# A decoder block in fp32 halves on one core: another order of work for the helpers of TensorE in block 1

**Profiler page.** The page is one execution under the profiler, slowest core; times in us unless marked ns, Lnnn a source line. Parts: engine busy times, 40 slices in busy tenths (PEclk is TensorE's granted clock), DMA queues, the critical chain, the costliest instruction groups (busy, mean ns, idle before and its releaser), DMA issues.

```text
span 2800.1 us, 35091 instructions
## 1 busy us (share of the span) xinstructions
PE 2763.9 (99%) x13208; PEld 2258.3 (81%) x13208; DVE 1899.8 (68%) x2657; ACT 1364.5 (49%) x2195; POOL 188.7 (7%) x130
## 2 busy tenths in 40 slices
PE   8999999899999999999999999999999999999998
PEld 7888777678888888888777788888888888888887
DVE  7888565674866667678766524988245866666787
ACT  7333466423645544444455414887123655544452
POOL 0233212100000000000123200000000000000000
PEclk9999999999999999999999999999999999999999
DMA  4333432333344465532311121212123443384442
GB/s 158 106 110 101 166 106 98 129 105 143 127 150 158 151 258 206 183 111 88 136 59 56 46 60 53 61 53 60 46 68 136 147 153 152 135 328 160 155 136 72
DMA packets 99184, 344.71 MB, mean 123 GB/s; under 512 B 10832, under 2 KB 10960, under 8 KB 92752
## 3 DMA queue, kind: packets, MB, share of 16 engines
q1 hardware_dynamic: 97728, 337.83, 34.8%
q10 hardware_dynamic: 1296, 4.72, 0.6%
HBM read 246.04 MB, written 96.47 MB: 122 GB/s over the span
## 4 chain that ended last, share of the span: by engine, by line
PE 79%; DVE 2%; issue 1%; ACT 1%; DMA 1%; POOLq 0%; POOL 0%; SPq 0%; DVEq 0%; ACTq 0%
PE ps L475 20%; PE pa L3348 11%; PE ps L3348 11%; PE ps L3377 9%; PE pa L3377 8%; PE ps L2968 7%; PE pa L475 4%; PE ps L3395 3%; PE ps L3263 2%; PE pa L3088 1%; PE pa L3133 1%; PE pa L3099 1%; DMA k_rraw<-hff 1%; PE ps L3019 0%; PE pa L3059 0%
## 5 line engine op out<-in xcount | busy, mean ns | idle before, releaser
L465 DVE TENSOR_TENSOR w_lo<-w_raw,w_hi 128x1024 fp32r<-128x1024 f32 (+1 forms) x110 | 137.3, 1248 | 252.2 <-ACT w_hi L459 252.2
L459 ACT ACTIVATE w_hi<-w_raw 128x1024 fp32r<-128x1024 f32 (+1 forms) x110 | 112.4, 1023 | 294.0 <-PE ps L475 166.4
L1555 ACT ACTIVATE krh<-k_rraw 128x512 fp32r<-128x512 f32 x192 | 121.1, 631 | 233.0 <-PE ps L3377 113.1
L2490 DVE TENSOR_TENSOR krl<-k_rraw,krh 128x512 fp32r<-128x512 f32 x192 | 132.6, 691 | 133.7 <-ACT krh L1555 133.5
L475 PE MATMUL ps<-a_hi,w_hi 128*128 128x512 f32 x688 | 212.1, 390 | 0.0
L475 PE MATMUL ps<-a_lo,w_hi 128*128 128x512 f32 x688 | 212.0, 389 | 0.0
L475 PE MATMUL ps<-a_hi,w_lo 128*128 128x512 f32 x688 | 212.0, 389 | 0.0
L3348 PE MATMUL pa<-xh,fwh 128*128 128x512 f32 x448 | 174.6, 390 | 0.0
L3348 PE MATMUL ps<-xl,fwh 128*128 128x512 f32 x448 | 174.5, 389 | 0.0
L3348 PE MATMUL pa<-xl,fwh 128*128 128x512 f32 x448 | 174.5, 389 | 0.0
L3348 PE MATMUL pa<-xh,fwl 128*128 128x512 f32 x448 | 174.5, 389 | 0.0
(11 more groups left out here) (441 smaller groups left out, 6726.1 us busy)
## 6 DMA issues: line engine op xcount, KB each, us to landing
k_rraw<-hff SPq DMA_DIRECT2D x224, 256.0 KB, 2.8
w_raw<-wstream SPq DMA_DIRECT2D x110, 512.0 KB, 3.6
hff<-hbuf SPq DMA_DIRECT2D x32, 1024.0 KB, 3.8
wA<-wff SPq DMA_DIRECT2D x16, 2048.0 KB, 8.8
hff<-hbuf SPq DMA_DIRECT2D x32, 768.0 KB, 3.2
w_raw<-wff SPq DMA_DIRECT2D x32, 512.0 KB, 4.3
f_raw<-wff SPq DMA_DIRECT2D x32, 512.0 KB, 4.5
proj<-res SPq DMA_DIRECT2D x24, 512.0 KB, 5.4
```

What stands on the lines that cost most here:

```text
L459: nc.scalar.activation(w_hi[:, slot, 0:n], w_raw[:, slot, 0:n], ACT.Copy).then_inc(s_whi, 1)
L465: nc.vector.tensor_tensor(w_lo[:, slot, 0:n], w_raw[:, slot, 0:n], w_hi[:, slot, 0:n].bitcast(F32), ALU.subtract).then_inc(s_wlo, 1)
L1555: nc.scalar.activation(k_r[e % 4][0][:], k_rraw[:, r % 4], ACT.Copy).then_inc(sem("s_khi"), 1)
L2490: nc.vector.tensor_tensor(k_r[e % 4][1][:], k_rraw[:, r % 4], k_r[e % 4][0][:].bitcast(F32), ALU.subtract).then_inc(sem("s_klo"), 1)
```

**Starting point.**

- time: 2802.91 us median of 3 (2800.89 to 2803.94)
- profiled execution: 2801.92 us, span 2800.1 us
- busy share: PE, PE loads, DVE, ACT, POOL: 99%, 81%, 68%, 49%, 7%
- granted clock over the span: 0.997
- PE waits for gate eviction, once, ahead of the first pair: 2.4 us
- waits near there: ACT for the broadcast, DVE for w_hi: 6.9 us, 6.1 us
- PE waits for a mixed tile at the pool output (L3263): 1.6 us
- PE waits for sm in attention: 2.0 us, longest 1.8 us (at 492 us)
- PE waits in the last pair; for w_lo near 617 us: 0.8 us; 0.9 us
- granted clock 490 to 500 us; 515 to 525 us: 0.83; 0.84

**Reference program.**

```python
u = _rmsnorm(h, norm_mix_g[l])
z = jnp.einsum('bsd,dn->bsn', u, w_in[l])
q, k, v, pz, ga, gp = jnp.split(z, offs, axis=-1)
a = _attention_branch(q, k, v).astype(dt)    # 12 heads of 64; windows dilated by 1, 4, 16; softmax over the 3 groups
p = _pool_branch(pz, w_pool_grp[l], pool_scale[l]).astype(dt)   # trailing means of 2, 4, 8, 16 tokens, a map per group, a scale
merged = (jax.nn.sigmoid(ga) * jnp.einsum('bsc,cd->bsd', a, w_att_out[l])
          + jax.nn.sigmoid(gp) * jnp.einsum('bsc,cd->bsd', p, w_pool_out[l]))
h = h + jnp.einsum('bsd,de->bse', merged, w_out[l])
```

**Modification.** What is computed stays, and the kinds of instructions that do it. ScalarE and VectorE get other lists around the first pair, in the attention steps and in the mixing; GpSimd's windows stay, but VectorE and ScalarE take up two of their tiles two steps earlier. Two weight loads are issued ahead of the pool loads. The tanh of a unit moves from the step after it to the fourth step after it (its store waits for it), the low half of the weights from the first to the third. TensorE swaps two products of the last pair, waits on one gate less for unit 3, and places its four spreads later.

```diff
@@ -55,7 +55,7 @@
 N_PROJ = len(P_UNITS) // 2
-LAST_ORDER = (1, 4, 5, 6, 0, 2, 3)
+LAST_ORDER = (1, 4, 5, 0, 6, 2, 3)
 PREFILL = 24
@@ -123,7 +123,7 @@
 T_END.update({U_PO[n]: T_PO[n] + 1 for n in range(KT)})
-SPREAD_AT = {(2, 3): 0, (3, 0): 1, (3, 3): 2, (4, 0): 3}
+SPREAD_AT = {(3, 0): 0, (3, 3): 1, (4, 0): 2, (4, 3): 3}
 
@@ -439,8 +439,8 @@
 
-        PHI_STEPS = {10: 0, 18: 1, 26: 2, 34: 3, 44: 4, 48: 5}
-        PLO_STEPS = {11: 0, 19: 1, 27: 2, 35: 3, 45: 4, 49: 5}
+        PHI_STEPS = {10: 0, 18: 1, 26: 2, 34: 3, 42: 4, 46: 5}
+        PLO_STEPS = {11: 0, 19: 1, 27: 2, 35: 3, 43: 4, 47: 5}
         LASTP = N_PROJ - 1
@@ -624,7 +624,7 @@
 
-                sp.wait_ge(sem("s_gtanh"), m + 1)
+                sp.wait_ge(sem("s_gtanh"), {0: 2, 1: 1}.get(m, m + 1))
                 sp.dma_start(gates[m], gate_at(m)).then_inc(sem(f"s_gst{m % 2}"), 16)
@@ -679,7 +679,7 @@
             proj_load(0)
-            for m in range(2):
+            for m in (1, 0):
                 gate_store(m)
@@ -698,13 +698,16 @@
                 v_load(p)
+            load_unit(sp, 6, 0)
             for t in range(2):
...
             proj_store(LASTP)
+            load_unit(sp, 7, 1)
             for t in range(2, 4):
...
             for m in range(N_START, N_GATE):
-                load_unit(sp, m + 2, m % 2)
+                if m >= 6:
+                    load_unit(sp, m + 2, m % 2)
                 gate_store(m)
@@ -835,6 +838,10 @@
 
+        def done_before(s, n):
+
+            return unit_at(1, s - n) if s >= n else None
+
         def next_operand(s, at):
@@ -954,7 +961,7 @@
 
-                act.wait_ge(sem("s_gev"), m + 1)
+                act.wait_ge(sem("s_gev"), {0: 2, 1: 1}.get(m, m + 1))
                 nc.scalar.activation(gate_at(m), gate_at(m), ACT.Tanh, scale=0.5).then_inc(sem("s_gtanh"), 1)
@@ -1018,7 +1025,7 @@
                 elif p == 0:
-                    act.wait_ge(sem("s_prod1"), 7 * LASTP + 4)
+                    act.wait_ge(sem("s_prod1"), 7 * LASTP + 5)
                 else:
@@ -1030,23 +1037,24 @@
                     scaled_input(k)
+                split_hi(act, 3, 1, 1, 2)
+                scaled_input(4)
+                t_hi(T1)
+                for k in range(5, KT):
+                    scaled_input(k)
                 copy_rb(0)
-                split_hi(act, 3, 1, 1, 2)
-                t_hi(T1)
-                for k in range(4, KT):
-                    scaled_input(k)
-                gate_tanh(0)
-                gate_tanh(1)
+                for m in (1, 0):
+                    gate_tanh(m)
                 proj_hi(0, 0)
                 proj_hi(0, 1)
-                gate_tanh(2)
                 t_hi(T3)
                 t_hi(T2)
+                proj_hi(0, 2)
+                proj_hi(0, 3)
                 act.wait_ge(sem("s_gst0"), 16)
...
                 t_hi(T4)
-                proj_hi(0, 2)
-                proj_hi(0, 3)
+                gate_tanh(2)
                 gate_tanh(3)
@@ -1063,7 +1071,7 @@
                 proj_copy(i, 4, 1)
-                proj_copy(i, 0, 4)
+                proj_copy(i, 0, 3)
                 split_hi(act, N_START, 0, N_START // 2, None)
@@ -1125,13 +1133,8 @@
                     p, q = divmod(s, STEPS_PER_PAIR)
-                    done = unit_at(1, s - 1) if s else None
                     if p + 1 < N_PAIR1 and V_STEP[1] <= q < V_STEP[1] + VB[1]:
                         v_out(VB[1] * (p + 1) + q - V_STEP[1])
-                    if done is not None:
-                        unit_hi(done)
-                    if s in PHI_STEPS:
-                        pool_hi(PHI_STEPS[s])
                     if 2 <= s < NS1 + 2:
@@ -1139,10 +1142,14 @@
                             o_out((s - 7) // 4)
+                    if s in PHI_STEPS:
+                        pool_hi(PHI_STEPS[s])
                     if next_operand(s, OP_STEP):
                         first_operand_hi(*next_operand(s, OP_STEP))
-                    if done is not None:
-                        gate_tanh(done)
+                    if done_before(s, 1) is not None:
+                        unit_hi(done_before(s, 1))
+                    if done_before(s, 4) is not None:
+                        gate_tanh(done_before(s, 4))
                 unit_hi(N_GATE - 1)
@@ -1359,19 +1366,21 @@
 
-            for n in range(3):
-                row_out(n)
+            row_out(0)
             mixed_hi(0)
-            for n in range(3, 6):
-                row_out(n)
+            row_out(1)
+            row_out(2)
             mixed_hi(1)
-            row_exp(0)
-            row_exp(1)
+            row_out(3)
             mixed_hi(2)
-            row_exp(2)
             unit_split(U_PO[0])
-            for i in range(3, 6):
-                mixed_hi(i)
+            mixed_hi(3)
+            row_out(4)
+            mixed_hi(4)
+            for g in range(3):
+                row_exp(g)
+            mixed_hi(5)
+            row_out(5)
             for n in range(1, 6):
@@ -1812,10 +1821,11 @@
 
-            def rms(n):
+            def rms(n, between):
 
...
                 nc.vector.tensor_scalar(ms[:], pa[:, 0, 0:8], 1.0 / D, EPS, ALU.mult, ALU.add).then_inc(sem("s_ms"), 1)
+                between()
                 dve.wait_ge(sem("s_rstd"), 1)
@@ -1920,9 +1930,10 @@
                     dve.wait_ge(s_outA, 1)
-                    dve.wait_ge(sem("s_rb"), 1)
                 else:
                     dve.wait_ge(s_mm, m + 1)
+                if m < 2:
+                    dve.wait_ge(sem("s_rb"), 1)
                 if 6 <= m < 14:
@@ -2010,18 +2021,17 @@
                 split_lo(dve, 2, 0, 1)
-                rms(0)
+                rms(0, lambda: t_sum(T1))
                 split_lo(dve, 3, 1, 2)
+                t_lo(T1)
+                gate_out(1)
                 gate_out(0)
-                t_sum(T1)
-                gate_out(1)
+                t_sum(T3)
                 proj_sum(0, 0)
-                t_lo(T1)
-                gate_out(2)
-                t_sum(T3)
-                t_sum(T2)
                 proj_lo(0, 0)
                 proj_lo(0, 1)
+                t_sum(T2)
+                gate_out(2)
                 t_sum(T4)
@@ -2057,10 +2067,11 @@
                 proj_p75(i, 3 * i + 2)
-                proj_u2(i, 4)
+                proj_u2(i, 3)
                 proj_out_tile(i, 1, 1, p_p7)
+                split_lo(dve, N_START, 0, None)
+                dve.wait_ge(sem("s_prod1"), 7 * i + 5)
                 proj_out_tile(i, 1, 0, proj_bank(i, 3))
-                split_lo(dve, N_START, 0, None)
                 first_operand_lo(0, 0)
@@ -2089,14 +2100,14 @@
                 for s in range(END1):
-                    done = unit_at(1, s - 1) if s else None
-                    if done is not None:
-                        split_lo(dve, done + 2, done % 2, done + 1)
                     if s < NS1:
...
                         add_max(2 * s + 1)
-                    if done is not None:
-                        gate_out(done)
+                    if done_before(s, 1) is not None:
+                        gate_out(done_before(s, 1))
+                    if done_before(s, 3) is not None:
+                        m = done_before(s, 3)
+                        split_lo(dve, m + 2, m % 2, m + 1)
                     if next_operand(s, OP_STEP + 1):
@@ -2265,29 +2276,31 @@
 
+            mixed_lo(0)
             dve.wait_ge(sem("s_rowc"), 3)
             link(nc.vector.tensor_tensor(mmin[:], mrow[0][:], mrow[1][:], ALU.min))
+            mixed_lo(1)
             link(nc.vector.tensor_tensor(mmin[:], mmin[:], mrow[2][:], ALU.min))
-            mixed_lo(0)
-            for g in range(3):
+            mixed_lo(2)
+            nc.vector.tensor_tensor(mrow[0][:], mrow[0][:], mmin[:], ALU.subtract).then_inc(sem("s_rowd"), 1)
+            unit_split(U_PO[0])
+            mixed_lo(3)
+            for g in (1, 2):
                 nc.vector.tensor_tensor(mrow[g][:], mrow[g][:], mmin[:], ALU.subtract).then_inc(sem("s_rowd"), 1)
-            mixed_lo(1)
-            dve.wait_ge(sem("s_rowc"), 6)
+            mixed_lo(4)
+            dve.wait_ge(sem("s_rowc"), 5)
             for g in range(2):
...
                 link(nc.vector.tensor_tensor(lrow[:, g], lrow[:, g], mrow[g][:], ALU.mult))
-            mixed_lo(2)
+            mixed_lo(5)
+            dve.wait_ge(sem("s_rowc"), 6)
             dve.wait_ge(sem("s_rowe"), 3)
             link(nc.vector.tensor_tensor(lrow[:, 2], lrow[:, 2], mrow[2][:], ALU.mult))
+            unit_split(U_PO[1])
             link(nc.vector.tensor_tensor(lrow[:, 0], lrow[:, 0], lrow[:, 1], ALU.add))
             link(nc.vector.tensor_tensor(lrow[:, 0], lrow[:, 0], lrow[:, 2], ALU.add))
-            unit_split(U_PO[0])
-            mixed_lo(3)
             reciprocal_of_sum(0)
-            mixed_lo(4)
             reciprocal_of_sum(1)
-            mixed_lo(5)
-            unit_split(U_PO[1])
             for g in range(3):
@@ -2304,33 +2317,36 @@
```

(27 more changed lines are left out.)

**Predicted.** TensorE was taken as the bound, busy 99% of the span. About 27 us of waits and lost clock removed, against 18 us added by late loads, gave net about 9 us faster: 2794 us, range 2780 to 2807 us.

**After the run.** About level: a run takes 0.29% more time than it did.

The changed kernel takes 2811.11 us (median of 15 runs, 2807.13 to 2812.45) where the kernel before takes 2802.53 us (median of 15, 2800.89 to 2806.62): a ratio of 1.0029, 95% interval 1.0022 to 1.0036. It is 0.3% slower. The profiled spans are 2809.7 us and 2800.1 us.

The account below looks back on a forecast made before the run.

Parts of the forecast that it names:

- 27 us removed: First 640 us: TensorE's waits, and the half clock that can follow them, would go, about 27 us in sum.
- 18 us added: Pairs 2 to 5: TensorE would wait behind late gate stores, 12 to 24 us in all, taken as 18 us.
- Late stores: Attention: gate stores ahead of q, k, v in the load queue make TensorE wait 3 to 5 us in four pairs.
- two steps: Attention: the slack left between a gate's store and v's transposes, five steps after the unit before; a step is some 4.2 us.
- perhaps some: Attention: clock perhaps lost after the waits for late loads, within the estimate of 12 to 24 us.
- pair start: Ahead of the first pair: waits of 2.4 and 4.8 us and a low clock after them; 8.5 us back.
- last pair: At the last pair: 0.8 us would be removed.
- value copies: Attention, five pairs: the value copies that hold the transposes, 7.5 us of waits, would go.
- late pool tile: Near 492 us: the late pool tile's wait and the clock dip to 0.83 would give 3 us.
- mixing: Mixing: 7.1 us of waits, mostly for mixed tiles, and a clock dip to 0.84; moving row copies later gives about 7 us.
- late weight: In the first 640 us: one late weight would give 0.9 us.
- The rival stated at 2808 us: Four late loads each idle TensorE 5 us, then halve its clock; pair start gives half: about 2808 us; chance of slower 0.13.

**Why the prediction was wrong.**

The forecast was 2794 us, 9 us faster than before; the kernel came out 8.6 us slower by the medians. The main cause is the late tanh of the gates: with the tanh put back to the step after its unit and all else changed, the kernel took 2789.33 us instead of 2811.11 us, so that one move costs 22 us. SyncE issues in program order and waits for the tanh before it issues the store of a gate, so the loads of q, k and v of the next pair, which stand behind that store, are issued late: with these three loads issued ahead of the store, and the tanh still late, the kernel took 2794.26 us.

The prediction was a sum, about 27 us removed and 18 us added. The 27 us took nearly every wait of TensorE in the first 640 us as gone; with the tanh put back to the step after its unit (the early tanh below) TensorE still waits 16.9 us in its first 1000 us, where it was 27.2 us before. Point by point:

- *Late stores would hold the loads of four pairs, 3 to 5 us each.* Right in place and size: four waits of the value transposes, 3.4 to 3.8 us. The prediction gave the loads "two steps" of 4.2 us between store and transposes; without the wait they would have been 4.65 us apart, one step. The sum itself went by 4.4 us and so came out right. The term as a whole was too small: 18 us taken, 22.6 us measured (an attention of 226.1 us against 203.5 us with the early tanh). Of these 15.9 us are idle time of TensorE and 6.7 us are matmuls that ran longer. The lost clock had been entered as "perhaps some"; the granted clock over the attention is 0.95 with the late tanh and 0.99 without. The granted clock was 1.00 before the first of the four waits and 0.50 from 344 to 346 us, right behind it; two matmuls of 512 columns take 0.61 us ahead of the wait and 1.05 us there. The Trainium skill, in "TensorE: Matmul & The Clock Gate", the part on the HAM clock gate, says that the array has a clock of 1.2 GHz when idle and 2.4 GHz when busy. The trace agrees in the two levels, 0.50 and 1.00 of 2.4 GHz. The Trainium skill, in "DMA: Bandwidth & Descriptors", on queues, rings and completion order, says that each DMA engine consumes the descriptors of a ring in order, though a later one may finish its write before an earlier one. The trace shows only landings: the weights, issued last of five transfers, landed at about 343.8 us, behind the last of q, k and v at 342.6 us.
- *The pair start would give back 8.5 us and the last pair 0.8 us.* Right: TensorE reaches the attention 8.8 us earlier. The 4.8 us wait for the third product ahead of the first pair is 1.7 us, and the clock behind it is 1.00 where it was 0.54.
- *The waits for the value copies and the late pool tile would go, 10.5 us.* Half right. With the tanh put back the attention takes 203.5 us against 208.3 us before, 4.8 us. The value copies still hold the transposes for 3.0 us (7.5 before), and a new wait of 2.4 us for an output copy of ScalarE stands near the end. The 2.0 us of waits for masked scores, which the prediction put down to the late pool tile, are gone; no run shows which of the moves removed them.
- *The mixing would gain about 7 us and the late weight 0.9 us.* This is the step that failed most: 7.9 us were credited, and the mixing came out 1.0 us longer, 119.3 us against 118.3 us; with the old mixing put back beside the late tanh the kernel took 2810.52 us, no other time than 2811.11. With the early tanh the new mixing took 120.5 us. The early waits did shrink. Others took their place, as the timelines show, first two lines of the kernel before (the splits of the first and third pool weights), then the changed kernel:

```profile
527.67 1.04 ACT L459 ACTIVATE w_hi<-w_raw 128x1024 fp32r<-128x1024 f32 x1
...
550.22 1.22 DVE L465 TENSOR_TENSOR w_lo<-w_raw,w_hi 128x1024 fp32r<-128x1024 f32 x1
```

```profile
536.60 1.06 ACT L459 ACTIVATE w_hi<-w_raw 128x1024 fp32r<-128x1024 f32 x1 [5.64 <-DMA w_raw<-wstream]
537.56 1.10 ACT L1356 ACTIVATE phi<-ps,vec 128x1024 fp32r<-128x1024 f32 x1
537.69 1.23 DVE L465 TENSOR_TENSOR w_lo<-w_raw,w_hi 128x1024 fp32r<-128x1024 f32 x1 [3.64 <-ACT w_hi L459]
...
540.16 0.73 PE L3262 MATMUL ps<-phi,w_hi 128*128 128x512 f32 x2 [2.48 <-DVE plo L2237]
...
552.21 1.06 ACT L459 ACTIVATE w_hi<-w_raw 128x1024 fp32r<-128x1024 f32 x1 [3.72 <-PE ps L3279]
552.54 6.72 DVE L2277 RECIPROCAL mmin<-lrow 4x512 f32<-4x512 f32 x2
...
559.29 3.71 DVE L2305 TENSOR_TENSOR wrow<-mrow,mmin 4x1024 f32<-4x1024 f32 x3
...
564.17 1.22 DVE L465 TENSOR_TENSOR w_lo<-w_raw,w_hi 128x1024 fp32r<-128x1024 f32 x1
...
565.44 1.22 PE L3279 MATMUL ps<-mix_hi,w_hi 128*128 128x512 f32 x2 [5.17 <-DVE w_lo L465]
```

In both kernels the split of the first pool weights (w_hi) stands ahead of the fourth mixed tile in ScalarE's list. Before, with all six row copies and the three row exponents ahead of it, ScalarE came to it 20.5 us after the row sums and did not wait. In the new list, with four copies and no exponent ahead of it, it came to it 14.8 us after the row sums, and the weights landed 20.4 us after them (536.6 us): ScalarE stood for 5.64 us, the high half of the tile began 21.4 us after the row sums, as before, TensorE waited 2.48 us for it, and the copies that had been moved back still had to follow. VectorE stood for 3.64 us for the high half of the same weights. The reciprocals (6.72 us), which lay among the mixed tiles before, now come behind them, and with the weights of the groups (3.71 us) they stand ahead of the low half of the third pool weights. That half came 48.0 us after the row sums where it was 43.0 us before, though its high half was ready at 553.3 us; TensorE waited 5.17 us, and the clock was 0.54 in the next 5 us. Waits of 8.0 us became waits of 9.2 us. The prediction followed the tiles through the new lists, but neither when the weights land nor what the later softmax chain pushes back.

By terms, against the forecast: pair start and last pair 0.5 us short, late tanh 4.6 us dearer, other moves in the attention 5.7 us short, mixing 8.9 us short; 19.7 us together. The sign went wrong since a debt of the right kind was set against a credit of 27 us that was worth half: without the late tanh the kernel is 13.5 us faster (2789.33 against 2802.84 us, ratio 0.9948, 0.9931 to 0.9964). The rival stated at 2808 us named the right cause, a late load in each of four pairs and the clock behind it. That its time is near is in part luck: it took 28 us for the late loads, which cost 22.6 us, and half of the gain at the pair start, which came in full, and it left the mixing's credit standing.

The late tanh alone, put into the kernel before, cost far more, 60 us (2863.29 us). There ScalarE splits the next weights, which also stand behind the stores, ahead of its other work of the step, and waits 69.4 us for them, against 31.4 us in the changed kernel. So the changed order of ScalarE's steps probably softened what the late tanh did; no run has that order alone. How the remaining 5 us between the early tanh (2789.33 us) and the loads ahead of the store (2794.26 us) divide stays open.

**What to carry to other kernels.**

When work is moved later because its result "is not needed yet", look at what stands behind its store in the same queue: here three loads and a block of weights shared the fate of a gate that nothing near waited for. Count the slack of those loads in steps before and after, and price a wait with the clock that can follow it. And in lists run in order, a credit for one wait counts only after the next item in the new order has been followed to what it waits for in turn.

**What the runs showed of the hardware.**

Three of the four waits of TensorE for the value transposes in the changed kernel (3.84, 3.39 and 3.59 us) left a granted clock of 0.50 behind them, for another 3 to 6 us. The fourth, 3.36 us, did not: the clock stayed at 1.00 for the next 2 us of matmuls, and fell to 0.50 only behind a further wait of 3.38 us. Nor did the length of a wait decide it: the same wait for an output copy near the end of the attention left the clock at 1.00 in the changed kernel (2.40 us) and was followed by 0.50 with the tanh put back (2.42 us), and the 2.7 us wait near 318 us in the kernel before left it at 1.00 (315 to 325 us). In the changed kernel 6.0 us of the 17.8 us in the attention are matmuls that ran longer, not idle time.
